# Two opening units interleaved, plain f32 output projections in paired blocks, and eight more weight buffers in a DeltaNet/gMLP macaron layer

**Profile.** One profiled execution on the slowest core, in us unless ns is written; L12 is line 12 of the kernel. 1 busy time (PEld: TensorE's weight loads), 2 busy tenths in 40 slices (PEclk: granted clock), 3 DMA queues, 4 the chain that ended last, 5 costly groups with the idle time before them and its releaser, 6 DMA issues.

```text
span 1418.2 us, 25306 instructions; the slowest of 8 cores (1404.6 to 1418.2 us)
## 1 busy us (share of the span) xinstructions
PE 1356.2 (96%) x10778; PEld 1074.8 (76%) x10778; DVE 776.9 (55%) x1267; ACT 569.5 (40%) x838; POOL 139.8 (10%) x174
## 2 busy tenths in 40 slices
PE   4999999999999899999999999999988999998997
PEld 3888888888877688887788788787777755756786
DVE  4453444344768674454455435556865544427997
ACT  5232223122446742422342232345552352335885
POOL 1000000000176200100000000123411011010000
PEclk9999999999999999999999999999998999999999
DMA  4323233332342212222222222232215644449996
GB/s 145 119 90 104 89 104 90 104 90 85 101 147 91 75 61 90 75 75 76 90 75 75 80 85 61 65 93 75 90 56 158 191 135 151 134 150 297 301 333 226
DMA packets 47343, 167.74 MB, mean 118 GB/s; under 512 B 5280, under 2 KB 5424, under 8 KB 47232
## 3 DMA queue, kind: packets, MB, share of 16 engines
q1 hardware_dynamic: 45648, 161.04, 35.9%
q0 software_dynamic: 1296, 4.56, 1.1%
q10 hardware_dynamic: 288, 0.52, 0.1%
HBM read 165.58 MB, written 0.52 MB: 117 GB/s over the span
## 4 chain that ended last, share of the span: by engine, by line
PE 90%; DVE 6%; ACT 2%; issue 2%; DMA 1%; SPq 0%; DVEq 0%; ACTq 0%
PE acc L1308 21%; PE acc L1309 21%; PE acc L1310 21%; PE acc L1357 6%; PE acc L1328 2%; PE acc L1330 2%; PE acc L1329 2%; PE aux L1502 2%; PE aux L1492 1%; DVE w_lo L873 1%; PE acc L1342 1%; PE aux L1544 1%; PE aux L1385 1%; PE aux L1459 1%; PE aux L1472 1%
## 5 line engine op out<-in xcount | busy, mean ns | idle before, releaser
L585 ACT ACTIVATE w_hi<-w_raw 128x1024 fp32r<-128x1024 f32 (+1 forms) x252 | 261.6, 1042 | 590.4 <-PE acc L1310 560.2
L1308 PE MATMUL acc<-xh,w_hi 128*128 128x512 f32 (+1 forms) x976 | 395.3, 405 | 26.1 <-DVE w_lo L873 13.3
L1309 PE MATMUL acc<-xl,w_hi 128*128 128x512 f32 (+1 forms) x976 | 384.0, 393 | 0.0
L1310 PE MATMUL acc<-xh,w_lo 128*128 128x512 f32 (+1 forms) x976 | 383.8, 393 | 0.0
L873 DVE TENSOR_TENSOR w_lo<-w_raw,w_hi 128x1024 fp32r<-128x1024 f32 (+1 forms) x218 | 258.9, 1202 | 59.4 <-ACT w_hi L585 58.8
L1308 PEld LDWEIGHTS acc<-xh,w_hi 128*128 128x128 f32 (+1 forms) x976 | 184.6, 189 | 72.6 <-issue 19.3
L1310 PEld LDWEIGHTS acc<-xh,w_lo 128*128 128x128 f32 (+1 forms) x976 | 184.6, 189 | 40.8
L1309 PEld LDWEIGHTS acc<-xl,w_hi 128*128 128x128 f32 (+1 forms) x976 | 185.0, 190 | 39.8 <-issue 2.8
L1308 PE MATMUL acc<-hh,w_hi 128*128 128x512 f32 x352 | 139.6, 397 | 0.0
L1309 PE MATMUL acc<-hl,w_hi 128*128 128x512 f32 x352 | 137.1, 389 | 0.0
L1310 PE MATMUL acc<-hh,w_lo 128*128 128x512 f32 x352 | 137.1, 389 | 0.0
(11 more groups left out here) (279 smaller groups left out, 1572.2 us busy)
## 6 DMA issues: line engine op xcount, KB each, us to landing
w_raw<-in_w_gate SPq DMA_DIRECT2D x44, 512.0 KB, 3.5
w_raw<-in_w_up SPq DMA_DIRECT2D x44, 512.0 KB, 3.5
w_raw<-in_w_gu SPq DMA_DIRECT2D x44, 512.0 KB, 9.4
w_raw<-in_w_mix SPq DMA_DIRECT2D x40, 512.0 KB, 4.1
w_raw<-in_w_down SPq DMA_DIRECT2D x32, 512.0 KB, 3.5
w_raw<-in_w_dn SPq DMA_DIRECT2D x22, 512.0 KB, 13.0
w_raw<-in_w_k SPq DMA_DIRECT2D x16, 512.0 KB, 3.6
w_raw<-in_w_v SPq DMA_DIRECT2D x16, 512.0 KB, 3.5
```

The source lines that it names most:

```text
L585: A(his[b][:, 0:w], raws[r][:, 0:w], ACT.Copy).then_inc(w_hi_done, 1)
L1308: MM(o, hi[:, k, :], a[:, k, part], start=(k == 0), stop=False)
L1309: MM(o, hi[:, k, :], z_[:, k, part], start=False, stop=False)
L1310: last = MM(o, lo[:, k, :], a[:, k, part], start=False, stop=(k == kt - 1))
```

**Starting point.**

| | us |
|---|---|
| median of 3 runs | 1429.42 (1425.59, 1429.42, 1448.75) |
| the profiled execution, its own time | 1420.1 |
| its span on the slowest core (core 6) | 1418.2 |
| spans of the eight cores | 1404.6 to 1418.2 |
| granted TensorE clock of the cores, mean | 0.985 to 0.993 |

**Task.**

```python
h = x
h = h + 0.5 * swiglu(rmsnorm(h), w_gate1, w_up1, w_down1)      # D_FF = 2816
n = rmsnorm(h); proj = n @ w_in      # q|k|v | out gate | beta | decay | u | v | gate A | gate B
q, k, v = l2norm / silu of a causal 4-tap conv of the q|k|v columns
o = gated_delta_rule_chunked(q, k, v, beta, log_alpha)          # 8 heads of 128
y_a = (rmsnorm(o) * silu(g_out)) @ dn_w_o
y_b = (gelu(u) * (W_s layernorm(gelu(v)) + b)) @ gm_w_o
h = h + (sigmoid(gate_a) * y_a + sigmoid(gate_b) * y_b) @ w_out
h = h + 0.5 * swiglu(rmsnorm(h), w_gate2, w_up2, w_down2)
return rmsnorm(h, final_norm_w)
```

**Patch.**

- The first two units (gate 0 and up 0) are computed together, k tile by k tile (first_pair()). The first weight tile is loaded ahead of everything else. ACT and DVE split it and the next one between the x tiles, and the squares follow two tiles behind (ACT) and four behind (DVE), with four tiles to hold squares. The sums and the spread of the norm move into the third and the fourth unit.
- ya and wo become plain f32 on w_raw, without w_hi/w_lo; ol and ml with their DVE subtractions go.
- The two blocks of ya, the two of wo and the first two units of gu2 are interleaved in steps of two slots (pair()): a0 a1 b0 b1 a2 a3 b2 b3.
- Eight more raw buffers lie over xh and xl. The eight ya slots are loaded into them among the middle's weights; the eight wo slots follow in the same buffers. The eleven others hold gu2 and dn2 alone. load_order() is the new order of SyncE's loads.
- The final norm's first block is multiplied by the norm weight, and its squares are reduced, during the second dn2 block. At the end ACT scales the first block while DVE scales the second, and two queues store.

```diff
-PLAIN = ("q", "gv", "gu", "go", "ga", "gb", "yb")
+PLAIN = ("q", "gv", "gu", "go", "ga", "gb", "yb", "ya", "wo")
...
+    def pair(self, kind, first=0):
+        a, b = (self.unit(kind, 0, first + j, 0) for j in range(2))
+        order = [(x, s) for half in ((0, 1), (2, 3)) for x in (a, b) for s in half]
+        for x in (a, b):
+            x.kts = [KPS] * (DT // KPS)
+            x.slots = [len(self.kts) + order.index((x, s)) for s in range(len(x.kts))]
+        self.kts += order
+        return order
...
+    tail = plan.pair("ya") + plan.pair("wo") + plan.pair("gu2")
+    for b in range(2, GU2):
+        x = plan.unit("gu2", 0, b, 0, [KPS] * (DT // KPS))
+        tail += [(x, s) for s in range(DT // KPS)]
+    blocks(tail, "dn2", NB, FT // KPS)
...
+        raws += [tile(f"w_raw{len(raws) + j}", [P, DT * P], f32, (XH_AT, XL_AT)[j // 4] + 4 * KB * (j % 4)) for j in range(8)]
+        FREED = len(raws) - 8
...
+            m = n - first_tail
+            return FREED + m % 8 if m < 16 else RAW_TAIL[(m - 16) % len(RAW_TAIL)]
...
-        m_flips = {(U["ya", 0, 1, 0], 2): 0, (U["wo", 0, 0, 0], 0): 1}
+        m_flips = {(U["ya", 0, 1, 0], 2): 0, (U["wo", 0, 0, 0], 1): 1}
...
+        def load_order():
+            t = first_tail
+            order = list(range(2, t))
+            for j in range(8):
+                order.insert(order.index(U["gu", 0, 0, 0].slots[0]) + 5 * j, t + j)
+            order += range(t + 16, t + 24)
+            for j in range(3):
+                order += [t + 8 + j, t + 24 + j]
+            return order + list(range(t + 11, t + 16)) + list(range(t + 27, len(plan.kts)))
...
+            sp.dma_start(raws[0][:, :], slot_source(0)).then_inc(w_loaded[0], 16)
             sp.dma_start(vecs[:, :], vec).then_inc(vec_in, 16)
             for k in range(DT):
                 sp.dma_start(h[:, k, :], x[0, k]).then_inc(x_in[0][k], 16)
-                if k < 2:
-                    sp.dma_start(raws[k][:, :], slot_source(k)).then_inc(w_loaded[k], 16)
+                if k == 0:
+                    sp.dma_start(raws[1][:, :], slot_source(1)).then_inc(w_loaded[1], 16)
...
+                    if b >= FREED:
+                        sp.wait_ge(*slot_used(U["v", 1, HEADS - 1, 0].slots[0]))
```

ScalarE's list at the opening, then its part of the tail:

```diff
-                if k == 0:
-                    splits(1)
-                square(0, k)
+                if k < 2:
+                    splits(k)
+                else:
+                    square(0, k - 2)
+            splits(2)
+            square(0, DT - 2)
+            square(0, DT - 1)
+            root(0, aux[0])
+            ahead(0)
+            broadcast(0, aux[0])
...
-                if u.kind == "gu2" and u.i == 0 and s == 1:
+                if u.kind == "gu2" and u.i == 1 and s == 1:
                     act.wait_ge(rows_stat, 1)
...
+            act.wait_ge(rows_stat, 5)
+            A(st[:, 14:15], st[:, 15:16], ACT.Sqrt, bias=st[:, 14:15], scale=1.0 / D).then_inc(rows_root, 1)
+            act.wait_ge(rows_stat, 6)
+            act.wait_ge(tl["out"], 1)
+            A(y_out[:, 0:BLK], y_out[:, 0:BLK], ACT.Copy, scale=st[:, 14:15]).then_inc(tl["out_0"], 1)
```

VectorE's part of the tail:

```diff
-                if u.kind == "gu2" and u.i == 0 and s == 0:
+                if u.kind == "gu2" and u.i == 1 and s == 0:
                     dve.wait_ge(rows_sq, NB)
                     nc.vector.tensor_reduce(st[:, 12:13], sq2[:, :], AX.X, add).then_inc(rows_stat, 1)
...
+                if u.kind == "dn2" and u.i == 1 and s == 1:
+                    dve.wait_ge(tl["h3"], 1)
+                    dve.wait_ge(fw_in, 16)
+                    TT(y_out[:, 0:BLK], h3[:, 0:BLK], fw[:, 0:BLK], mult).then_inc(tl["out"], 1)
+                    dve.wait_ge(rows_sq, NB + 1)
+                    nc.vector.tensor_reduce(st[:, 14:15], sq2[:, 0:BLK], AX.X, add).then_inc(rows_stat, 1)
+                    dve.wait_ge(rows_stat, 3)
+                    TS(st[:, 14:15], st[:, 14:15], 1.0 / D, RMS_EPS, mult, add).then_inc(rows_stat, 1)
```

TensorE's list:

```diff
+            def first_pair(pair):
+                for k in range(DT):
+                    pe.wait_ge(nm["ready"], k + 1)
+                    for u in pair:
+                        n = u.slots[0]
+                        b = split_of[n]
+                        hi, lo = (t[b][:, :].rearrange("p (k m) -> p k m", m=P) for t in (his, los))
+                        if k == 0:
+                            pe.wait_ge(*lo_done(n))
+                        MM(acc[u.u][:, :], hi[:, k, :], xh[:, k, :], start=(k == 0), stop=False)
+                        MM(acc[u.u][:, :], hi[:, k, :], xl[:, k, :], start=False, stop=False)
+                        last = MM(acc[u.u][:, :], lo[:, k, :], xh[:, k, :], start=False, stop=(k == DT - 1))
...
+                    if u is ffn[0][2]:
+                        between = {4: lambda: sums(0, aux[0])}
+                    if u is ffn[0][3]:
+                        between = {2: lambda: spread(0, aux[0])}
...
-                    positions(u, s, lambda k: oh[:, k, :], lambda k: ol[:, k, :],
-                              ready=(lambda k: [(tl["ol"], k // HG + 1)]) if first else None)
+                    plain_positions(u, s, lambda k: oh[:, k, :],
+                                    ready=(lambda k: (tl["oh"], k // HG + 1)) if first else None)
```

More of the change, by code:

```diff
@@ L274, in build @@
         conv_late = tile("conv_late", [P, HALF + 8], f32, GATE_AT)
+        sq0 = [over("sq_first", ("AT", 1), [P, HALF]), gate_s, up_s, rstd[1]]
         sq, conv_in = over("sq", ("AT", 1), [P, HALF]), over("conv_in", ("Ktm", 0), [P, HALF + 8])
@@ L288, in build @@
         fw = tile("fw", own, f32, H_AT)
-        oh, ol, mh, ml = (tile(n, feat, f32r, K_AT + 4 * KB * j) for j, n in enumerate(("oh", "ol", "mh", "ml")))
+        oh, mh = (tile(n, feat, f32, K_AT + 4 * KB * j) for j, n in enumerate(("oh", "mh")))
         x2h, x2l = (tile(n, feat, f32r, V_AT + 4 * KB * j) for j, n in enumerate(("x2h", "x2l")))
@@ L330, in build @@
         tl = {n: sem(f"tail_{n}") for n in (
-            "o_sq", "o_var", "o_root", "o_inv", "o_n", "on", "oT", "oh", "ol", "ya", "m", "mT", "mh", "ml", "h2",
-            "h2T", "x2h", "x2l", "silu", "hid", "hidT", "hh", "hl", "h3", "out")}
+            "o_sq", "o_var", "o_root", "o_inv", "o_n", "on", "oT", "oh", "ya", "m", "mT", "mh", "h2",
+            "h2T", "x2h", "x2l", "silu", "hid", "hidT", "hh", "hl", "h3", "out", "out_0")}
         conv_index = {}
@@ L850, in _ @@
                 tail_piece(u, s)
[L851 to L856 removed]
+            act.wait_ge(rows_stat, 5)
[3 more added lines that the diff above has]
+            A(y_out[:, 0:BLK], y_out[:, 0:BLK], ACT.Copy, scale=st[:, 14:15]).then_inc(tl["out_0"], 1)
+            act.wait_ge(tl["out_0"], 1)
+            act.dma_start(out[:, 0:BLK], y_out[:, 0:BLK]).then_inc(out_sem, 16)
         @block.vector
@@ L1165, in _ @@
                 low(0, k, V_N1)
-                if k == 0:
-                    splits(1)
+                if k < 2:
+                    splits(k)
+                if k >= 4:
+                    add_square(0, k - 4)
+            splits(2)
+            for k in range(DT - 4, DT):
                 add_square(0, k)
             dve.wait_ge(cst_in, 80)
+            inverse(0)
+            ahead(0)
             for u in ffn[0]:
-                if u.u == 0:
-                    inverse(0)
                 ffn_piece(u)
@@ L1218, in _ @@
                 mid_piece(u, part)
-            for g in range(2):
-                dve.wait_ge(tl["oh"], g + 1)
-                TT(ol[:, heads(g), :], bank[g, 0], oh[:, heads(g), :].bitcast(f32), sub).then_inc(tl["ol"], 1)
             def hidden_lo(b):
@@ L1292, in bank_free, with features @@
                     pe.wait_ge(*bank_read(plan.units[u.u - NACC]))
-            def features(u, a, z_, ready=None):
+            def features(u, a, z_, ready=None, between={}):
                 n = u.slots[0]
@@ L1305, in features @@
                 for k in range(kt):
+                    if k in between:
+                        between[k]()
                     if ready is not None:
@@ L1634, in _ @@
             pe.wait_ge(setup, 6)
-            for u in ffn[0]:
+            first_pair(ffn[0][0:2])
+            for u in ffn[0][2:]:
                 ffn_piece(u)
```

61 lines of the change are left out of this document (25 added, 36 removed).

**Estimate beforehand.** PE, busy 96% of the span, was taken as the bound. Opening -6.6, tail up to gu2 -1.0, dn2 +1.0 and end -0.6 made -7.2, from 1427.5 to 1420.3 us, said as 1420.5; range 1410 to 1431.

**After the run.** New time over old: 0.9895, so faster.

The changed kernel runs at a median of 1412.64 us against 1428.24 for the kernel before (four runs each); the ratio is 0.9895 [0.9853, 0.9938]. The second is the sharper one: it has more runs of the kernel before, and those of the first comparison (1425.59 to 1448.75) lie above nearly all of them; two later comparisons have the kernel before at medians of 1420.52 and 1422.26. So I take the gain to be 6.5 to 7.5 us, where the forecast said 7.2.

The account below looks back on a forecast made before the run.

Parts of the forecast that it names:

- Opening: First units computed as a pair: fifth unit starts at 42.2 instead of 48.8, a gain of 6.6 us.
- I keep 13.4 for h1: Opening: the second x tile still lands at 13.4 us, as the last of the same five transfers.
- The waits costed at nothing: ya and wo: merged blocks and mh are done behind two or more slots of other blocks, so their waits cost nothing.
- The gu2 pair: Early gu2: PE stops 1.4 us for h2 and 3.6 ahead of the hid transpose, giving back most of the gain.
- The eight new buffers cost nothing and give nothing here; the ya loads lie in stretches with a DMA share of 0.51: Tail transfers: gu2 slots fall behind 6.6 us, under 5 of some 15 slots on chip, so buffers change nothing.
- The slower rival: ya loads ahead of the middle's weights make PE wait 12.4 us, in all +5.2, 1432.7 us; chance 0.06.
- gain 0.6: End of the kernel: scalings side by side and stores from two queues save 0.6 us (0.3 to 0.9).
- The sum: Whole kernel: -6.6 - 1.0 + 1.0 - 0.6 = -7.2 us.
- -1.0 + 1.0: Tail: 1.0 us gained up to the gu2 pair, 1.0 lost to DVE's new steps in dn2's second block.
- Plain products and pairs bring no shorter tail, the opening wins alone: Tail gains nothing and dn2's loss stays: -5 to -6 us, inside the forecast's range; no chance of its own.
- The rival without the pair's stop: gu2: ACT's table load and root come early, tail gains 6.3, in all -12.5, 1415 us; chance 0.14.
- the base: Time of the kernel before, taken as 1427.5 us, the middle of two runs, 1425.59 and 1429.42.

Follow-up runs that it names:

- The second: Comparison of the unedited changed kernel, run again, with the kernel before on the same chip: medians 1413.43 and 1420.89 us, ratio 0.9954 [0.994, 0.9967].
- the first comparison: Changed kernel against the kernel before, four runs each: medians 1412.64 and 1428.24 us, ratio 0.9895 [0.9853, 0.9938].
- e5: Changed kernel with the gu2 pair's first hidden transpose three slots later: 1411.56 us, ratio 0.9968 [0.993, 1.0007].
- e4: Changed kernel with the eight ya loads behind all of the middle's weights instead of among them: 1409.65 us, ratio 0.9929 [0.9916, 0.9942].
- e1: Changed kernel again with no edit, beside the kernel before on the same chip: 1413.43 us, ratio 0.9954 [0.994, 0.9967].
- e7: Changed kernel without the eight more buffers, loads in the order of the list: ratio 0.993 [0.9898, 0.9961].
- e8: Changed kernel with ya loads behind the middle's weights, first hidden transpose three slots later, DVE's new dn2 steps at the eighth slot: 1406.85 us, ratio 0.9897.
- e10: e8 without the eight more buffers, loads in the order of the list: 1410.92 us, ratio 0.9923 [0.9906, 0.9939].
- e12: Changed kernel with DVE's new steps at the eighth slot of the second dn2 block instead of the second: 1416.17 us, one execution.
- e2: Kernel before with only the changed kernel's opening: 1413.1 us, ratio 0.9953 [0.994, 0.9967].
- e9: Changed kernel with each of the eight ya loads issued a second time, four loads later: 1416.55 us, ratio 0.9964 [0.995, 0.9978].

**Why the prediction was right, and where not.**

**Opening: right in mechanism, 2.1 us off in one term.** The step "I keep 13.4 for h1" took the landing from the slowest core of before. Over the cores it varies by more than 2 us, and in the shown execution h1 has landed by 11.30. From the second unit's start to the fifth's the prediction had 42.2 - 16.5 = 25.7 us; measured 40.48 - 14.28 = 26.2. On the mean of the cores the fifth unit starts 6.4 us earlier (47.05 before, 40.68 after) and hh 5.3 to 6.2, against 6.6. The stop before the fifth unit came, for w_lo, as said (0.75, 1.1 predicted).

**ya and wo: right.** The first gu2 matmul comes 29.17 us after ya's first; the prediction had 1308.7 - 1279.5 = 29.2. The waits costed at nothing are at most 0.3. Twenty plain records take 8.75 again, so 0.86 us for a k tile. By the rule of the Trainium skill ("FP8 and Floating Point Precision", section TensorE Precision Notes), true FP32 is four passes; an estimate of four times 0.2265 would be 0.91, and 20 records 9.2. The row decides.

**The gu2 pair: right.** The stop for h2 was 0.79 (1.4 predicted), the one ahead of hid 3.04 (3.6), from gu2's first matmul to the hid transpose 14.3 us (15.0), and the clock fell behind it. That this stop is what gives the gain back is shown by e5: moved, gu2 is 3.8 us shorter. On the chain, silu starts at 1317.13, right behind a table load of 1.28 from 1315.84. The Trainium skill ("ScalarE: Activation LUTs", section What ACT_TABLE_LOAD costs) has about 1283 ns for the load, which agrees, and a drain of about 1380 ns with it, for 2.66 in all; the rows beside this load show none: the split ahead of it ends at 1315.82.

**Transfers in the tail: wrong, twice.** "The eight new buffers cost nothing and give nothing here; the ya loads lie in stretches with a DMA share of 0.51" is the step that failed. The loads cost about 2 us of middle (165.6 against 163.5), and 3.5 us between e4 and e1 by time. A DMA share of 0.51 was taken as room; it didn't tell what the transfers do to PE's trains of small matmuls beside them, whose stops end behind packets of instructions. The slower rival had these loads in view and got a chance of 0.06, against it that "no stop of PE in these stretches names a transfer". That stayed true, and the middle grew all the same. The rival's own price, 12.4 us by waits for weights, was as wrong. And "give nothing" held only while PE stopped ahead of hid (e7 equals e4); without that stop the buffers are worth about 3 us (e8 against e10). The comparison of 1.55 us a load with 1.42 us a slot was the right one, but at a share of 1.00 the reserve has to last to dn2's end.

**dn2: right. The end: wrong.** Two stops for w_lo in dn2's second block came, 0.51 and 0.64 on the slowest core, up to 2.3 together on others; e12 takes 0.8 off on the mean of the cores, where the loss was put at 1.0; against the kernel before it can't be told (dn2 takes 31.0 us there and 32.2 in e2, with the same code). At the end the reduction won nothing, as said, and the scalings and the stores ran side by side. But the "gain 0.6" from that didn't come: from dn2's last matmul to the end of the span the cores take 7.56 us on the mean before (7.63 in e2, with the same code) and 7.64 after. The second store is issued 0.67 us sooner, and the two then take 2.6 and 2.8 us to land instead of 2.1: the last one lands 2.75 us after the first was issued before, 2.86 after. The failed step is to count a store's earlier issue as an earlier end.

**The sum** came to 7.2, and that the time moved by 6.5 to 7.5 is in part luck. By the table the opening gave 6.0 to 6.2 us (after, e1), the middle took back 1.2 to 2.7, which wasn't in the sum, and the end gave nothing where 0.6 was counted. The tail, down to dn2's last matmul, gave 0.5 to 1.0 against the kernel before, where -1.0 + 1.0 made nothing; that is within what the table can't tell. On the mean of the eight cores' spans the gain is 5.8 (1413.3 to 1407.5), less than by the slowest core. "Plain products and pairs bring no shorter tail, the opening wins alone" was told as a case inside the forecast's range, and by time that is what happened. The rival without the pair's stop had 1415, nearer to 1412.64 than the forecast's 1420.5; the stop came all the same, 3.05 us on the mean of the cores, and the distance is that of the base.

Open: by what way the loads for ya make PE's instruction packets come too late, and whether the longer stops brought e9's lower clock. No run here took that apart.

**What to carry to other kernels.**

A transfer that is moved into a quiet stretch isn't free because the DMA share there is 0.5: measure that stretch with and without it, and sum PE's stops that name no cause, since the named waits may not show it; then look which packets land just ahead of where PE goes on. A reserve of buffers that gives nothing while the consumer stops for another reason can become worth having once that reason is gone; so try fixes together as well as alone. When units are interleaved, a later step (here the hid transpose) that lay three slots behind its producer may lie one slot behind: recount the slots for every step keyed to a place in the list.

**What the runs showed of the hardware.**

- Loads of 512 KB beside trains of 32x32 matmuls lengthen PE's stops that have no named cause: 4.2 us without, 6.2 with 8 loads, 8.5 with 16, at a DMA share of 0.34 to 0.73 in the stretches of 20 us that I read.
- 474 of the 475 stops of this kind over 0.3 us end 1.1 to 1.7 us after a packet of 16 KB of queue 8, "instruction", has landed.
- Two stores of 256 KB issued 0.03 us apart from two queues land no sooner than two issued 0.67 us apart from one: the last 2.86 and 2.75 us after the first's issue.
- The same first loads land 2 to 3 us apart on the eight cores of one execution, in either order of issue (w_hi from 11.56 to 13.80, 11.93 to 14.81).
- The granted clock was below 1.00 after PE's stop of 3.04 us ahead of hid (0.93 in 1320 to 1340) and stayed at 1.00 there when that stop was gone (e5 and e8, all eight cores).
